# First attention of a two-layer encoder: unnormalised probabilities are turned, and the reciprocal sums are applied once for each pair of heads

## The edit

The exponentials are turned as they are; their row sums of a pair of heads are kept side by side. The outputs of a pair (`O`, 128 x 258) are multiplied once by the reciprocals. These have queries along partitions and are needed along the free axis, so they are stored to DRAM and loaded again with a broadcast over 64 partitions for each head; for the last pair, TensorE turns and broadcasts them into PSUM. In the tail, `keep_busy` is cut from 4 to 1.

```diff
-                dve = normalise_on_dve(n)
                 b, former = turn_bank(n), n - 1
...
                 if in_tail(n) and n + 2 < UNITS:
-                    keep_busy(b, 0, 4)
-                pe.wait_ge(p_readyD if dve else p_readyA, normalised(n, dve) + 1)
+                    keep_busy(b, 0, 1)
+                pe.wait_ge(p_exp, n + 1)
...
-            def normalise(n):
-                i = n % 2
-                act.wait_ge(rd_done, n + 1)
-                keys = keys_of(n)
-                A(Pr[0:QR, i, 0:keys], Pr[0:QR, i, 0:keys], ACT.Identity, scale=rd[0:QR, i:i + 1]).then_inc(p_readyA, 1)
...
-            def reciprocal(n):
-                i = n % 2
-                dve.wait_ge(p_exp, n + 1)
-                V_.reciprocal(rd[0:QR, i:i + 1], dn[0:QR, i:i + 1]).then_inc(rd_done, 1)
-
-            def normalise(n):
-                i = n % 2
-                dve.wait_ge(rd_done, n + 1)
-                keys = keys_of(n)
-                V_.tensor_scalar(Pr[0:QR, i, 0:keys], Pr[0:QR, i, 0:keys], rd[0:QR, i:i + 1], None, ALU.mult).then_inc(p_readyD, 1)
+            def reciprocal(p):
+
+                dve.wait_ge(p_exp, UNITS_P * (p + 1))
+                V_.reciprocal(rd[0:QR, p % 2, :], dn[0:QR, p % 2, :]).then_inc(rd_done, 1)
...
+            def store_recip(p):
+                sp.wait_ge(rd_done, p + 1)
+                sp.dma_start(dR[p].rearrange("j q -> q j"), rd[0:QR, p % 2, :],
+                             allow_slow_non_contiguous=True).then_inc(recip_out, 16)
+
+            def load_recip(p):
+                sp.wait_ge(recip_out, 16 * (p + 1))
+                if p:
+                    sp.wait_ge(o_div, p)
+                for e in range(2):
+                    sp.dma_start(recip[64 * e:64 * e + 64],
+                                 dR[p:p + 1, QT * e:QT * e + QT].rearrange("p j q -> p (j q)").partition_broadcast(64)[:, 0, :]
+                                 ).then_inc(recip_in, 16)
...
+            def divide(hp):
+
+                dve.wait_ge(o_add, 2 * hp + 2)
+                if hp < KT - 1:
+                    dve.wait_ge(recip_in, 32 * (hp + 1))
+                    by = recip[:]
+                else:
+                    dve.wait_ge(recip_ps, 1)
+                    by = bank(2, 0, W)
+                V_.tensor_tensor(O[:, hp, :], O[:, hp, :], by, ALU.mult).then_inc(o_div, 1)
...
             def out_high(hp):
-                act.wait_ge(o_add, 2 * hp + 2)
+                act.wait_ge(o_div, hp + 1)
                 A(Os[:, hp, 0, :], O[:, hp, :], ACT.Copy).then_inc(os_hi, 1)
...
+            reciprocal(KT - 1)
+            dve.wait_ge(rd_done, KT)
+            for j in range(UNITS_P):
+                last = V_.tensor_scalar(rd_w[0:QR, j % QT, j // QT, :], mean_w[0:QR, 0:HD], rd[0:QR, 1, j:j + 1], float(D),
+                                        ALU.mult, ALU.mult)
+            last.then_inc(rd_wide, 1)
             add_values(NH - 1)
+            divide(KT - 1)
             out_low(KT - 1)
...
+            pe.wait_ge(rd_wide, 1)
+            for r in range(QT):
+                last = pe.matmul(bank(2, r * QR, r * QR + QR), rd_w[0:QR, r].rearrange("p e d -> p (e d)"), id_f[0:QR, 0:QR],
+                                 start=True, stop=True)
+            last.then_inc(recip_ps, 1)
             keep_busy(6, 0, 7)
```

More of the change, by code:

```diff
@@ L186, in in_tail @@
     return n >= TAIL
[L189 to L195, removed]
 def turn_bank(n):
@@ L207, in outputs_at, with divided_at @@
         return [i]
-    return [KT - 2] if i == UNITS_G // 2 + 1 else []
+    return [KT - 2] if i == UNITS_G // 2 + 2 else []
+UNITS_P = 2 * QT
+def divided_at(n):
+    p = (n - UNITS_P - 2) // UNITS_P
+    if n == UNITS - 5:
+        return [KT - 2]
+    return [p] if n % UNITS_P == 2 and 0 <= p < KT - 2 else []
 def dots(n):
@@ L299, in program @@
         bias = [at(f"bias{i}", [P, T], F32, kb) for i, kb in enumerate((193, 180.75))]
+        dn = at("dn", [P, 2, UNITS_P], F32, 180.625)
+        rd = at("rd", [P, 2, UNITS_P], F32, 180.6875)
+        rd_w = at("rd_w", [P, QT, 2, HD], F32, 152.5)
         O = at("O", [P, KT, W], F32, 184.75)
@@ L360, in program @@
         coef = at("coef", [P, 40], F32, CB + 5.625)
[L361 to L377, removed]
+        conv_s = at("conv_s", [P, 2, 2 * FT, 4], F32, CB + 5.78125)
+        bf_s = at("bf_s", [P, 1], F32, CB + 7.15625)
+        sink_s = at("sink_s", [P, 8], F32, CB + 7.1875)
+        valid_s = at("valid_s", [P, 2, 2], F32, CB + 7.21875)
+        eps_s = at("eps_s", [P, 1], F32, CB + 7.25)
+        one_s = at("one_s", [P, 1], F32, CB + 7.28125)
+        mx = at("mx", [P, 2], F32, CB + 7.3125)
+        nm = at("nm", [P, 2], F32, CB + 7.34375)
+        mxB = at("mxB", [P, 2, 4], F32, CB + 7.375)
+        nmB = at("nmB", [P, 2, 4], F32, CB + 7.40625)
+        dnB = at("dnB", [P, 2, 4], F32, CB + 7.4375)
+        esB = at("esB", [P, 2, 4], F32, CB + 7.46875)
+        rdB = at("rdB", [P, 2, 4], F32, CB + 7.5)
+        z_w = at("z_w", [P, 2, KT * NH], F32R, CB + 7.5625)
+        tmpO = at("tmpO", [P, W], F32, CB + 7.5625)
+        recip = at("recip", [P, W], F32, CB + 8.59375)
         PS = ctx.enter_context(nc.psum_tensor("banks", [P, 8, HALF], F32))
@@ L389, in program @@
         dF = nc.dram_tensor("scratch_f", [NH, T], F32).ap()
+        dR = nc.dram_tensor("scratch_r", [KT - 1, UNITS_P, QR], F32).ap()
         set_done = sem("set_done")
@@ L416, in program @@
         s_ps, s_max, nm_done, p_exp, rd_done = (sem(s) for s in ("s_ps", "s_max", "nm_done", "p_exp", "rd_done"))
-        p_readyA, p_readyD = sem("p_readyA"), sem("p_readyD")
+        recip_out, recip_in, rd_wide, recip_ps, o_div = (sem(s) for s in ("recip_out", "recip_in", "rd_wide", "recip_ps", "o_div"))
         tp_ps, pt_hi, pt_lo = sem("tp_ps"), sem("pt_hi"), sem("pt_lo")
@@ L545, in _ @@
                     load_row(sp, ADA0)
+            def store_recip(p):
[10 more added lines that the diff above has]
+                                 ).then_inc(recip_in, 16)
             j = ADA0 + 3
             for n in range(UNITS):
+                if n % UNITS_P == 0 and n >= UNITS_P and n // UNITS_P < KT - 1:
+                    store_recip(n // UNITS_P - 1)
+                if n % UNITS_P == 1 and n >= UNITS_P and n // UNITS_P < KT - 1:
+                    load_recip(n // UNITS_P - 1)
                 for _ in range(min(sum(dots(n)), ADA_FFN - j)):
@@ L558, in _ @@
             for t in range(T_OUT_A, TILES):
+                if t == T_OUT_A + 1:
+                    store_recip(KT - 2)
+                if t == T_OUT_A + 5:
+                    load_recip(KT - 2)
                 if t == T_OUT_A + RING:
@@ L1016, in exponentials @@
                 A(Pr[0:QR, n % 2, 0:keys], banks2(2 * (n % 2))[0:QR, 0:keys], ACT.Exp,
-                  bias=nm[0:QR, n % 2:n % 2 + 1], accum_out=dn[0:QR, n % 2:n % 2 + 1]).then_inc(p_exp, 1)
+                  bias=nm[0:QR, n % 2:n % 2 + 1], accum_out=dn[0:QR, n // UNITS_P % 2, n % UNITS_P:n % UNITS_P + 1]).then_inc(p_exp, 1)
                 h, r = divmod(n, QT)
@@ L1064, in _ @@
                     exponentials(o - START_OPS + 2)
-            normalise(0)
             for n in range(UNITS):
@@ L1070, in _ @@
                     project_high(o)
-                if n + 1 < UNITS and not normalise_on_dve(n + 1):
-                    normalise(n + 1)
                 if n + 2 < UNITS:
@@ L1386, in _ @@
                     maxima(o - START_OPS + 3)
-                if o >= START_OPS - 2:
-                    reciprocal(o - START_OPS + 2)
             for n in range(UNITS):
@@ L1392, in _ @@
                     maxima(n + 2)
[L1393 to L1396, removed]
                 if n % QT == 0 and in_tail(n - 1):
@@ L1404, in _ @@
                 dot_rows(min(1, dots(n)[0]))
-                if not in_tail(n):
-                    reciprocal(n + 2)
+                if n % UNITS_P == UNITS_P // 2 and n < UNITS - UNITS_P:
+                    reciprocal(n // UNITS_P)
                 for o in ended(b):
@@ L1414, in _ @@
                 dot_rows(dots(n)[1])
+                for hp in divided_at(n):
+                    divide(hp)
                 for hp in outputs_at(n - 1):
                     out_low(hp)
+            reciprocal(KT - 1)
[4 more added lines that the diff above has]
+            last.then_inc(rd_wide, 1)
             add_values(NH - 1)
+            divide(KT - 1)
             out_low(KT - 1)
```

## What the kernel has to compute

```python
D_MODEL, SEQ, HEAD_DIM, D_FF = 1024, 1024, 64, 2816     # 16 heads in the first attention

def _forgetting_attention(h, w_in, b_f, w_o):
    proj = h @ w_in                                     # q, k, v and 16 forget gates
    ...
    F = jnp.cumsum(logf, axis=1)
    ...
        s = jnp.einsum('bqhd,bkhd->bhqk', qi, k).astype(jnp.float32) * scale
        s = s + Fi[..., None] - F_k[:, :, None, :]
        s = jnp.where(kpos[None, :] <= qpos[:, None], s, NEG)
        p = jax.nn.softmax(s, axis=-1).astype(v.dtype)
        return jnp.einsum('bhqk,bkhd->bqhd', p, v)
    ...
    return o @ w_o

# layer 0: x += g1 * forgetting_attention(h);   x += g2 * conv_ffn(h)
# layer 1: shared K/V, x += g1 * windowed attention(h);   x += g2 * conv_ffn(h);   final RMSNorm
```

## The kernel as it stood

| what | before |
|---|---|
| time, median of 3 runs | 839.01 us (838.75 to 860.14) |
| the profiled execution: time, and span of its slowest core | 839.51 us, 837.7 us |
| TensorE busy | 778.5 us, 93% |
| VectorE busy | 565.1 us, 67% |
| ScalarE busy | 410.2 us, 49% |
| GpSimd busy | 349.0 us, 42% |
| units of the first attention | about 105 to 415 us |
| output projection, then FFN of layer 0 | 417 to 435 us, 442 to 636 us |
| ScalarE's multiplications of the probabilities (L1026), 104 to 415 us | 40 of 1,106 ns, 44.2 us |
| VectorE's reciprocals (L1347) in the tail | about 0.15 us each |
| GpSimd's longest wait for a free place in the ring, before 453 us | 11.9 us |

### Profiler output for the unedited kernel

One profiled execution on the slowest core, in us unless ns is written; L12 is line 12 of the kernel. 1 busy time (PEld: TensorE's weight loads), 2 busy tenths in 40 slices (PEclk: granted clock), 3 DMA queues, 4 the chain that ended last, 5 costly groups with the idle time before them and its releaser, 6 DMA issues.

```text
span 837.7 us, 15305 instructions; the slowest of 8 cores (832.3 to 837.7 us)
## 1 busy us (share of the span) xinstructions
PE 778.5 (93%) x5875; PEld 717.9 (86%) x5875; DVE 565.1 (67%) x1158; ACT 410.2 (49%) x787; POOL 349.0 (42%) x443
## 2 busy tenths in 40 slices
PE   7688799998999899998899999999999989999996
PEld 5356778897889788986899999999999888999996
DVE  0698468887788778858647987786865274566401
ACT  4535246555655565565455766665445542433300
POOL 0002424207420742015994999999995000000000
PEclk9879989999999999999999999999999999999999
DMA  8951546756676555407761876666979975699900
GB/s 256 340 192 51 154 151 179 223 179 202 186 212 180 202 187 191 127 27 210 264 204 49 275 231 218 228 240 207 314 253 304 323 279 176 189 331 328 339 22 26
DMA packets 49744, 172.72 MB, mean 206 GB/s; under 512 B 5906, under 2 KB 8338, under 8 KB 49544
## 3 DMA queue, kind: packets, MB, share of 16 engines
q1 hardware_dynamic: 46760, 161.63, 58.6%
q10 hardware_dynamic: 2912, 10.11, 4.5%
HBM read 171.13 MB, written 0.59 MB: 205 GB/s over the span
## 4 chain that ended last, share of the span: by engine, by line
PE 48%; DVE 20%; POOL 15%; issue 9%; ACT 7%; DMA 2%; DVEq 0%; ACTq 0%; POOLq 0%
PE banks L618 44%; POOL splB L594 15%; DVE banks L1340 3%; DVE ada_first L1252 2%; PE banks L713 2%; DVE ada_raw L1252 2%; DVE PT L1360 2%; DVE K L1325 2%; DVE Q L1320 1%; PE banks L640 1%; DMA X<-in_x_t 1%; ACT PB L1209 1%; DVE X L1277 1%; ACT Pr L1016 1%; DMA bias<-scratch_f 1%
## 5 line engine op out<-in xcount | busy, mean ns | idle before, releaser
L594 POOL TENSOR_TENSOR splB<-rawB,splB 128x256 fp32r<-128x256 f32 x248 | 226.0, 949 | 12.5 <-ACT splB L941 11.9
L590 POOL TENSOR_SCALAR splA<-rawA 128x256 fp32r<-128x256 f32 x80 | 42.6, 557 | 228.5 <-PE banks L618 214.2
L1252 DVE CUSTOM_DVE_ANT_0 ada_raw<-ada_raw,cb,modb 128x1024 f32<-128x1024 f32 x96 | 134.4, 1404 | 1.1 <-DMA ada_raw<-in_ada_t 0.8
L618 PE MATMUL banks<-H,splA 128*128 128x512 f32 (+1 forms) x576 | 130.6, 373 | 0.0
L618 PE MATMUL banks<-H,splB 128*128 128x258 f32 x1056 | 126.9, 282 | 1.8 <-DVE cG L1507 0.7
L618 PEld LDWEIGHTS banks<-H,splB 128*128 128x128 f32 x1056 | 126.3, 189 | 2.4 <-issue 0.9
L618 PEld LDWEIGHTS banks<-H,splA 128*128 128x128 f32 x576 | 96.8, 199 | 15.9 <-issue 1.0
L1016 ACT ACTIVATE Pr<-banks,nm 86x1024 f32<-86x1024 f32 (+1 forms) x48 | 51.8, 1080 | 97.4 <-DVE nm L1342 97.4
L618 PE MATMUL banks<-splA,H 128*128 128x256 f32 x672 | 90.9, 286 | 5.5 <-DVE splA L1247 4.0
L618 PEld LDWEIGHTS banks<-splA,H 128*128 128x128 f32 x672 | 84.2, 191 | 7.7 <-DVE splA L1247 4.4
L941 ACT ACTIVATE splB<-rawB 128x1024 fp32r<-128x1024 f32 x71 | 74.5, 1052 | 25.6 <-DMA rawB<-in_w_stream 24.6
(11 more groups left out here) (143 smaller groups left out, 1195.8 us busy)
## 6 DMA issues: line engine op xcount, KB each, us to landing
ada_raw<-in_ada_t SPq DMA_DIRECT2D x96, 512.0 KB, 4.9
rawC<-in_w_stream SPq DMA_DIRECT2D x82, 512.0 KB, 12.8
rawB<-in_w_stream SPq DMA_DIRECT2D x78, 512.0 KB, 6.1
rawA<-in_w_stream SPq DMA_DIRECT2D x22, 512.0 KB, 4.5
ada_first<-in_ada_t SPq DMA_DIRECT2D x8, 1024.0 KB, 19.6
bias<-scratch_f ACTq DMA_DIRECT2D x16, 512.0 KB, 5.2
X<-in_x_t SPq DMA_DIRECT2D x4, 1024.0 KB, 14.9
X<-in_x_t SPq DMA_DIRECT2D x1, 1032.0 KB, 11.1
```

The costliest lines, as they stand in the source:

```text
L590: last = pool.tensor_scalar(to[:, 0, q], raw[:, q], 1.0, 1.0, ALU.mult, ALU.mult)
L594: last = pool.tensor_tensor(to[:, 1, q], raw[:, q], to[:, 0, q].bitcast(F32), ALU.subtract)
L618: last = pe.matmul(dst, stat, mov, start=start, stop=stop)
L1252: V_.tensor_tensor_reduce(raw, raw, cb[:], 1.0, modb[:, b:b + 1], ALU.mult, ALU.add, mods[:, b:b + 1]).then_inc(ada_step, 1)
```

## Measured

The kernel now needs 8.7% more time.

| what | before | after |
|---|---|---|
| time, median | 839.2 us (4 runs) | 912.91 us (4 runs) |
| ratio | | 1.0874, 95% interval 1.0849 to 1.0899 |
| span of the slowest core in the profiled execution | 837.7 us | 909.5 us |
| TensorE, VectorE, ScalarE busy | 778.5, 565.1, 410.2 us | 784.2, 556.4, 370.0 us |
| the output projection goes on after the last head (150 multiplications) | 417.18 us | 489.14 us |

The account below looks back on a forecast made before the run. It took TensorE to set the pace up to unit 39, and VectorE's multiplication to stand in the tail's chain, with TensorE's own work limiting the gain. Sum: 2 + 6 - 0.5, or 7.5 us faster: 832 us, between 827 and 838.

Parts of the forecast that it names:

- 2 us from the stage with fillers: Up to unit 39, only TensorE's idle time of 1.4 to 3.8 us per window and its clock cost return: 2 us.
- 6 us from the tail: In the tail, VectorE's multiplications and reciprocals go, about 1.1 us a unit; TensorE's own work limits the gain to some 6 us.
- 0.5 us lost to the last pair's multiplication: At the last pair, the chain gains a multiplication of about 0.45 us, counted as 0.5 us lost.
- The way to the other side: At six pairs, SyncE's wait for the store delays rows; TensorE pauses 2.3 us, loses 1.5 us of clock: 854 us, chance 0.02.
- ScalarE's multiplications were off the path up to unit 39: Up to unit 39, TensorE sets the pace, so ScalarE's 44 us of multiplications lie off the path.
- GpSimd's bound: In the FFN after the tail, GpSimd's splitting lets about 6 us of earlier start be used before TensorE would wait.

## Review

### Why the prediction was wrong

The prediction was 832 us, 7.5 us faster; the kernel took 912.9 us, 74 us slower.

**The main cause.** Each of seven pairs of heads stores its 516 reciprocals to DRAM as single numbers of 4 bytes at neighbouring addresses. Such a store holds up the transfers issued around it: a row of the modulation issued 0.4 us after one landed after 19.7 us, where rows take 4.9 us in the median of the kernel before. VectorE waited 52.3 us for rows and 20.8 us for reciprocals before it went on to what TensorE needed; TensorE waited behind it in six pauses of 6.2 to 16.2 us, 69 us together, and worked at half its clock for a while after each. With the store left out and everything else of the change kept, the kernel took 836.1 us; with the same bytes stored as 86 rows of 24 bytes, 839.8 us; with the same 516 numbers 64 bytes apart, 845.4 us.

**The step that failed.** The sum had no term for the trip of the reciprocals through DRAM: 2 us from the stage with fillers, 6 us from the tail, 0.5 us lost to the last pair's multiplication. The store was looked at only as something that is waited for, and not for what it does to the transfers beside it. What stood in place of this missing term was a loss of some 77 us (912.9 us with the stores, 836.1 without them). A store is 2 KB in a kernel that moves 173 MB, and its price did not lie in its bytes.

**The way to the other side** was named in the right place, with the wrong mechanism and size: SyncE's wait for the store, six pauses of 2.3 us and some clock, 854 us, with a chance of 0.02. The wait is not the cause. Without it the kernel took 917.6 us, and with the load so much later that SyncE's waits for the stores fell from 58.3 to 7.2 us it took 920.8 us. The pauses were of 6.2 to 16.2 us, since what sets them is how late a row lands and not what a pause of TensorE had cost before. The kernel keeps few rows ahead, and one that is 15 us late finds nothing left to hide behind.

**What held, and what was luck.** With the store left out the change is faster: ratio 0.9939 (0.9892 to 0.9985), some 5 us against 7.5 forecast. ScalarE's multiplications were off the path up to unit 39, as forecast: without them ScalarE was busy for 34.8 instead of 46.7 of 84 us, and TensorE for 79.4 instead of 80.2. The 2 us expected from TensorE's small pauses there did not come from them. About as much came from the first unit alone, where the multiplication did stand on the path: its turning began at 102.23 instead of 104.99 us on the profiled cores, and 2.4 us earlier in the mean of all eight, with 0.4 us more up to the tail. That the size of this term fits is luck.

The 6 us of the tail were too many. A unit went from 3.77 to 3.09 us, 3.4 us over five units, but the tail as a whole gained 1.7 us in the mean of the eight cores and nothing on the profiled one (36.1 us against 35.6 before). Two things took from it. On the profiled core a load of reciprocals landed 10.4 us after its issue, just too late for the division, which cost a pause of 2.4 us and half the clock for the next 16 multiplications. And the extra work at the end of the last pair was sized too small, at 0.45 us: from the last product with the values to the rest of the output projection it took 5.7 us there in place of 4.07 (413.11 to 417.18 us before), as the six small instructions that widen the reciprocals go first on VectorE (3.19 us in the changed kernel) and TensorE waits for them.

**GpSimd's bound**, 6 us of an earlier start, was not reached. In the profile of the kernel without the store the output projection went on at 414.4 us instead of 417.2, and TensorE waited for GpSimd's parts for 2.0 us, as before (1.9 us).

### What to carry to other kernels

Before a small transfer is put on a queue that feeds the critical engine, look at its pieces and where they go: 4 bytes each at neighbouring DRAM addresses are the worst case measured here, and a wait moved out of the way does not help, since it is the other transfers that land late. If numbers must cross from partitions to the free axis, store them as they lie (rows of 24 bytes cost next to nothing), pad them apart, or let TensorE turn them. And a change that frees an engine which is idle half of the time is worth only what the small waits around it return, here 5 of 839 us, so even one new transfer has to be priced before it.

### What the runs showed of the hardware that was not expected

The number of pieces matters little, and that they are 4 bytes small and lie side by side matters much: 516 pieces of 4 bytes side by side cost 82 us over seven stores (917.6 us, against 836.1 us with no store), 86 of them 63 us, 516 that are 8 bytes apart 47 us, and 516 that are 64 bytes apart 9 us; 86 pieces of 24 bytes, side by side too, cost 4 us. Halving the number from 516 to 258 changed nothing (901.7 to 909.3 us on four cores, against 894.1 to 909.5 us). The pieces at 8 bytes were also stored in another order, so their 47 us are not the distance's alone, and the padded ones spread over 33 KB instead of 2 KB.

The Trainium skill (DMA: Bandwidth & Descriptors, Specifications) gives 512 bytes as the smallest transfer for full rate, with the words "below this, SDMA does read-modify-write". The runs agree only in part: 24-byte rows and padded 4-byte pieces are below that as well and cost 3.7 and 9.3 us over seven stores, so size alone does not explain 82 us. That pieces which rewrite the same surroundings have to wait for each other would fit the gain from padding; this is an inference, it does not say by itself why 86 pieces cost nearly as much as 516, and no run looked at it directly, nor at which of the DMA engines a store holds. All eight cores stored at about the same time in every run, so what one core's store would cost alone is not shown. What the traces do show is that the engines are busy and slow meanwhile: in 8 us behind a store they moved 41 GB/s with a busy share of 1.06, where they moved 231 GB/s with 0.77 in the kernel before.

The loss crosses queues. With the store issued by ScalarE, late rows issued by SyncE still took 13.4 to 15.7 us to land, against 19.4 to 22.6 us with both in one queue and no wait for the store, and four cores took 861.1 to 864.8 us, against 908.1 to 915.8 us of all cores there. The Trainium skill (DMA: Bandwidth & Descriptors, Queues, rings and completion order) says that a DMA engine takes turns between the queues it has work for; the traces agree so far, since another queue lessened the delay and did not end it.
